# The inverse of a chunked RWKV-7 recurrence: its two groups of heads half a level apart

**Trace summary.** The page is one execution under the profiler, slowest core; times in us unless marked ns, Lnnn a source line. Parts: engine busy times, 40 slices in busy tenths (PEclk is TensorE's granted clock), DMA queues, the critical chain, the costliest instruction groups (busy, mean ns, idle before and its releaser), DMA issues.

```text
span 1542.2 us, 42750 instructions
## 1 busy us (share of the span) xinstructions
PE 1483.5 (96%) x19648; PEld 1073.4 (70%) x19648; DVE 504.8 (33%) x852; ACT 330.9 (21%) x638; POOL 146.9 (10%) x173
## 2 busy tenths in 40 slices
PE   8999999999988888999999999999999999999996
PEld 6778999977988877833656656656556556556564
DVE  3766555466954447512011011110110110110114
ACT  3766444345812223400000000000000000000001
POOL 3331000310014333100000000000000000000010
PEclk9999999999979999999999999999999999999998
DMA  9634455632410002599999999999999999999991
GB/s 267 239 110 137 163 176 179 239 106 83 137 49 4 4 4 97 206 370 406 403 422 406 406 421 404 417 411 407 417 407 409 417 413 404 422 403 410 420 375 50
DMA packets 41378, 432.69 MB, mean 281 GB/s; under 512 B 4919, under 2 KB 5031, under 8 KB 8824
## 3 DMA queue, kind: packets, MB, share of 16 engines
q1 hardware_dynamic: 37672, 417.56, 67.9%
q0 software_dynamic: 3536, 12.51, 2.8%
HBM read 425.95 MB, written 3.87 MB: 279 GB/s over the span
## 4 chain that ended last, share of the span: by engine, by line
PE 71%; DVE 2%; issue 1%; POOL 1%; ACT 1%; ACTq 0%; DVEq 0%
PE PS L1381 56%; PE PS L721 6%; PE PS L1115 4%; PE PS L1126 1%; DVE arena L1833 1%; PE PS L1315 1%; PE PS L766 1%; PE PS L1166 1%; ACT arena L1696 0%; PE PS L1139 0%; POOL z L672 0%; POOL arena L655 0%; DVE z L1833 0%; POOL arena L660 0%; PE PS L1261 0%
## 5 line engine op out<-in xcount | busy, mean ns | idle before, releaser
L1381 PE MATMUL PS<-ring,x_all 128*32 128x448 f32 x3072 | 298.4, 539 | 0.7 <-issue 0.7
L1381 PE MATMUL PS<-arena,x_all 128*32 128x448 f32 x3072 | 298.0, 539 | 0.0
L1381 PEld LDWEIGHTS PS<-arena,x_all 128*32 128x32 f32 x3072 | 153.9, 110 | 135.0 <-issue 135.0
L1381 PEld LDWEIGHTS PS<-ring,x_all 128*32 128x32 f32 x3072 | 154.1, 110 | 132.6 <-issue 130.0
L1833 DVE TENSOR_TENSOR experts<-experts,PS 128x1344 f32<-128x1344 f32 (+1 forms) x33 | 49.9, 1512 | 501.7 <-ACT experts L1746 257.7
L1833 DVE TENSOR_TENSOR w_lo<-ring,w_hi 128x2048 fp32r<-128x2048 f32 x54 | 124.6, 2308 | 88.0 <-PE PS L721 55.6
L1381 PE MATMUL PS<-arena,hid_T 128*32 128x256 f32 x2688 | 151.4, 379 | 0.0
L1381 PE MATMUL PS<-ring,hid_T 128*32 128x256 f32 x2688 | 151.4, 379 | 0.0
L1381 PEld LDWEIGHTS PS<-ring,hid_T 128*32 128x32 f32 x2688 | 104.6, 110 | 44.2 <-issue 2.8
L1381 PEld LDWEIGHTS PS<-arena,hid_T 128*32 128x32 f32 x2688 | 104.7, 110 | 42.2
L1483 ACT ACTIVATE w_hi<-ring 128x2048 fp32r<-128x2048 f32 x53 | 101.4, 1914 | 139.0 <-issue 83.3
(11 more groups left out here) (325 smaller groups left out, 1759.6 us busy)
## 6 DMA issues: line engine op xcount, KB each, us to landing
ring<-in_moe SPq DMA_DIRECT2D x96, 1792.0 KB, 9.5
arena<-in_moe SPq DMA_DIRECT2D x96, 1792.0 KB, 9.3
ring<-in_slabs SPq DMA_DIRECT2D x58, 1024.0 KB, 5.0
expert_rows<-experts POOLq DMA_DIRECT2D x7, 384.0 KB, 8.5
arena<-in_lora POOLq DMA_DIRECT2D x1, 1152.0 KB, 5.4
h<-in_h SPq DMA_DIRECT2D x2, 544.0 KB, 5.7
arena<-bias_lines POOLq DMA_DIRECT2D x1, 1056.0 KB, 21.9
arena<-bias_lines POOLq DMA_DIRECT2D x1, 1040.0 KB, 26.7
```

The lines of the kernel that those rows point to most:

```text
L1381: mm = pe.matmul(out(j, b), x(b), piece, start=first(b), stop=last, skip_group_check=True)
```

**Starting point.**

| what | value |
|---|---|
| median of 3 runs | 1540.28 us (1539.1 to 1541.06) |
| profiled execution, its own time | 1543.95 us |
| profiled execution, span | 1542.2 us |
| TensorE matmuls busy | 1483.5 us, 96% of the span |
| VectorE, ScalarE, GpSimd busy | 504.8, 330.9, 146.9 us |
| HBM traffic over the span | 279 GB/s |
| share of the chain that ended last: TensorE | 71% |

**Task.**

```python
def wkv7_scan(r, w, k, v, a, b):
    ...
    def step(S, inp):
        r_t, w_t, k_t, v_t, a_t, b_t = inp
        sa = jnp.einsum('bhij,bhj->bhi', S, a_t)
        S = S * w_t[:, :, None, :] + sa[..., None] * b_t[:, :, None, :] + v_t[..., None] * k_t[:, :, None, :]
        y = jnp.einsum('bhij,bhj->bhi', S, r_t)
        return S, y

    S0 = jnp.zeros((B, H, N, N), jnp.float32)
    _, ys = lax.scan(step, S0, xs)
    return ys.transpose(1, 0, 2, 3)
...
    y = wkv7_scan(r, decay, k, v, -kk, kk * a)
```

**Patch.** The parts `level` become `even` and `odd` ones. An `even` part does `u` of group 0 for level i and `tu`, `tut` of group 1 for level i - 1; an `odd` part does `u` of group 1 and `tu`, `tut` of group 0, both for level i. `u` of one group and `tu` of the other are issued alternately, head pair by head pair, in one sweep; `tut` follows by itself. After the last level comes one more `even` part. For this the transposed inverse of group 1 (`ttm`) has its halves unswapped, made by eight matmuls of its own (`lt`) and masked on VectorE; `xm` and `x` lie so too, and `sa` becomes a sweep over both groups. VectorE adds `tu` and `tut` separately. The wait for the last inverse moves behind the first product of a chunk, and GpSimd's receptance-key product moves from the part `x` to `sa` (the last one to `s`). The diff is cut where it renames or only adapts a name.

```diff
--- before.py
+++ after.py
@@ -89,30 +89,40 @@
 
     parts = {}
     for c in range(N_CH):
-        more = ["bk"] if c < N_CH - 1 else []
-        parts["first", c] = (halves(["b_ra", "k_ra", "l_v"] + more, c),
-                             halves(["b_ra", "k_ra", "ttm0", "ttm", "tm0", "tm", "vnat"] + more, c))
-        for i in range(len(levels_of(c))):
-            both = ("tu", "tut") if i < len(levels_of(c)) - 1 else ("tut",)
-            parts["level", c, i] = (halves(["u"], c, i) + [(x, c, i, g) for g in range(2) for x in both],
-                                    halves(["otm", "um", "t+"], c, i))
+        more, last = ["bk"] if c < N_CH - 1 else [], len(levels_of(c)) - 1
+        parts["first", c] = (halves(["b_ra", "k_ra"], c) + [("lt", c, 0, 1)] + halves(["l_v"] + more, c),
+                             halves(["b_ra", "k_ra"], c) + [("ttm0", c, 0, 0), ("ttn", c, 0, 1)] +
+                             halves(["ttm", "tm0", "tm", "vnat"] + more, c))
+        for i in range(last + 2):
+            done = [(x, c, i - 1, 1) for x in products_of(c, i - 1)]
+            new = [("u", c, i, 0)] if i <= last else []
+            parts["even", c, i] = (new + done, (halves(["otm"], c, i) + [("um", c, i, 0)] if new else []) +
+                                   [(x + "+", *y) for x, *y in done])
+            if new:
+                done = [(x, c, i, 0) for x in products_of(c, i)]
+                parts["odd", c, i] = ([("u", c, i, 1)] + done, [("um", c, i, 1)] + [(x + "+", *y) for x, *y in done])
         parts["x", c] = halves(["x"], c), halves(["xm"], c)
         parts["sa", c] = halves(["sa"], c), halves(["sam"], c)
         parts["y", c] = halves(["y"], c), halves(["y"], c)
         for i in range(2):
             parts[f"bonus{i}", c] = [("bonus", c, i, 0)], [("bonus", c, i, 0)]
         parts["s", c] = halves(["s"], c), halves(["st0", "st"], c)
-    order = [("first", 0)] + [("level", 0, i) for i in range(len(levels_of(0)))]
+    def inverse(c):
+
+        n = len(levels_of(c))
+        return [[("first", c)]] + [[("even", c, i), ("odd", c, i)] for i in range(n)] + [[("even", c, n)]]
+
+    order = [x for y in inverse(0) for x in y]
     for c in range(N_CH):
         state = [("x", c), ("sa", c)] + ([("y", c)] if c else []) + ([("s", c)] if c < N_CH - 1 else [])
         if c == N_CH - 1:
             state[1:1], state[3:3] = [("bonus0", c)], [("bonus1", c)]
         ahead = []
         if c + 1 < N_CH:
-            ahead = [("first", c + 1)] + [("level", c + 1, i) for i in range(len(levels_of(c + 1)))]
+            ahead = inverse(c + 1)
         while state or ahead:
             if ahead:
-                order.append(ahead.pop(0))
+                order.extend(ahead.pop(0))
             if state:
                 order.append(state.pop(0))
     pe = [x for part in order for x in parts[part][0]]
@@ -649,25 +668,30 @@
                     return masks[:, i:i + 1, 0:n].broadcast_to([P, KC // 2, n])
 
                 if part == "first":
+                    at = (slice(None), slice(0, 4), slice(0, n))
+                    pool.wait_ge(c_dve, DV["b_ra", c, 0, 0])
+                    pool.tensor_tensor(out=ttm[q][at], in0=ltm[q][at], in1=mask("low2T"), op=ALU.mult)\
+                        .then_inc(c_pool, 1)
                     for g in range(2):
                         at = (slice(None), slice(4 * g, 4 * g + 4), slice(0, n))
-                        pool.wait_ge(c_dve, DV["b_ra", c, 0, g])
-                        pool.tensor_tensor(out=ttm[q][at], in0=ltm[q][at], in1=mask("low2T"), op=ALU.mult)\
+                        if g:
+                            pool.wait_ge(c_dve, DV["ttn", c, 0, 1])
+                        else:
+                            pool.wait_ge(c_pool, PV["ttm0", c, 0, 0])
+                        pool.tensor_tensor(out=ttm[q][at], in0=ttm[q][at], in1=mask("eye64"), op=ALU.add)\
                             .then_inc(c_pool, 1)
+                elif part == "even" and level[0] < len(levels_of(c)):
                     for g in range(2):
                         at = (slice(None), slice(4 * g, 4 * g + 4), slice(0, n))
-                        pool.wait_ge(c_pool, PV["ttm0", c, 0, g])
-                        pool.tensor_tensor(out=ttm[q][at], in0=ttm[q][at], in1=mask("eye64"), op=ALU.add)\
-                            .then_inc(c_pool, 1)
-                elif part == "level":
-                    for g in range(2):
-                        at = (slice(None), slice(4 * g, 4 * g + 4), slice(0, n))
+                        if g and level[0] == 0:
+                            pool.wait_ge(c_dve, DV["b_ra", c, 0, 1])
                         if len(levels_done) >= 2:
                             pool.wait_ge(c_pe, PT[("u", *levels_done[-2], g)])
                         pool.tensor_tensor(out=otm[len(levels_done) % 2][at], in0=ltm[q][at],
                                            in1=mask(f"off{LEVELS[level[0]]}"), op=ALU.mult).then_inc(c_pool, 1)
                     levels_done.append((c, level[0]))
-                elif part == "x" and c:
+                if (part, c) in RECEPTANCE_AT:
+                    c, n = RECEPTANCE_AT[part, c], CH
                     at = (slice(None), slice(None), slice(START[c], START[c] + n))
                     pool.tensor_tensor(out=z[at], in0=r_[at], in1=k_[at], op=ALU.mult).then_inc(rk_steps, 1)
                     pool.wait_ge(rk_steps, c)
@@ -1129,14 +1142,13 @@
                         if i == 3 and count:
                             mm.then_inc(c_pe, 1)
 
-            def straight(b, n_out, width, lhsT, rhs, to_tokens):
+            def one_half(b, n_out, width, lhsT, rhs):
 
                 for g in (1, 0):
                     for i in range(4):
                         m = 4 * g + i
                         for p in range(2):
-                            q = half_of_tokens(m, p) if to_tokens else p
-                            mm = pe.matmul(PS[64 * q:64 * q + n_out, b + g, CH * i:CH * i + width],
+                            mm = pe.matmul(PS[64 * p:64 * p + n_out, b + g, CH * i:CH * i + width],
                                            lhsT(m, p), rhs(m, p), start=i == 0, stop=False, skip_group_check=True)
                     if g:
                         mm.then_inc(straight_done, 1)
@@ -1153,6 +1165,9 @@
                     q = half_of_tokens(m, p)
                     return x[64 * q:64 * q + tokens_of(c), m, 0:width]
                 return of_head
+
+            def by_inverse(x, c, width):
+                return lambda m, p: x[64 * p:64 * p + tokens_of(c), m, 0:width]
 
             def with_r_kk(x, c, b):
 
@@ -1181,17 +1197,23 @@
 
             pe.wait_ge(r_kept, 8)
             pe.wait_ge(pre_dve, PRE["st"])
-            levels = 0
             for part, c, *level in order:
                 n, q = tokens_of(c), c % 2
                 last = len(levels_of(c)) - 1
                 if part == "first":
                     A, B, K, V = (rows_of(x, c) for x in (kk, a_, k_, v_))
-                    for g in range(2):
-                        if c:
-                            dv(g, "t+", c - 1, len(levels_of(c - 1)) - 1)
                     with_r_kk(a_, c, 0)
+                    if c:
+                        for g in range(2):
+                            dv(g, "tut+", c - 1, len(levels_of(c - 1)) - 1)
                     with_r_kk(k_, c, 2)
+                    if c >= 2:
+                        dv(0, "st0", c - 2)
+                    for m in range(4, KC):
+                        for p in range(2):
+                            mm = pe.matmul(PS[64 * p:64 * p + CH, 6, 256 + CH * (m - 4):256 + CH * (m - 4) + n],
+                                           B(m, p), by_feature(kk, c)(m, p), start=True, stop=True)
+                    mm.then_inc(c_pe, 1)
                     for g in range(2):
                         dv(g, "b_ra", c)
                     all_heads(0, CH, CH, V, eye64, col=256, count=False)
@@ -1201,45 +1223,67 @@
                             dv(g, "k_ra", c)
                         all_heads(2, CH, CH, B, eye64, count=False)
                         all_heads(2, CH, CH, K, eye64, col=256)
-                elif part == "level":
-                    i = level[0]
-                    ttc = by_token(ttm[q], c, n)
-                    for g in range(2):
-                        dv(g, "otm", c, i)
+                elif part in ("even", "odd"):
+                    i, new = level[0], int(part == "odd")
+                    old, before = 1 - new, level[0] - 1 + new
+                    if i <= last:
+                        dv(new, "otm", c, i)
                         if i:
-                            dv(g, "t+", c, i - 1)
+                            dv(new, "tu+", c, i - 1)
                         else:
-                            dv(g, "vnat", c)
-                        per_head(g, 0, n, n, (by_token(otm[levels % 2], c, n), by_token(tm[q], c, n)))
-                    for g in range(2):
```

(96 more changed lines are left out.)

**Predicted.** The prediction took TensorE to bound the kernel, in the recurrence and in the expert stage after it. Its terms, 17 + 2 + 3 - 2.4, gave about 20 us saved: 1520 us, between 1510 and 1530.

**Outcome.** New time over old: 0.9948, so faster.

The kernel with the change takes 1531.67 us (median, 1531.28 to 1533.36) against 1539.69 us before (1538.7 to 1541.06), a ratio of 0.9948 with a 95% interval of 0.9933 to 0.9964: 8.0 us faster, where about 20 us were forecast and 1510 to 1530 us was the range.

What follows compares the result with a forecast made beforehand.

Steps and rivals of the forecast that it cites:

- The faster sweeps: Recurrence levels: 64 of 96 records go from 38 to 21 ns, 1.1 us in each of 16 levels, 17 us saved.
- Whatever the recurrence gives up should move the end by the same amount: TensorE is busy for most of the recurrence and almost without idle time in the expert stage, so savings reach the end.
- The chain allows it.: Half a level: sweep 0.68 us, add 0.42 us, hand-over about 0.25 us give some 1.35 us; the other product's 0.6 us fits.
- GpSimd's product moved away: Receptance work moved from ahead of the first mask product: about 0.8 us of a 1.74 us wait back, 3 us over four chunks.
- The product behind the inverse: In each of four chunks its 32 records get the fast rate, 0.5 us each, 2 us saved.
- the transposed matrix of the second group: Costs 16 records more a chunk, 0.6 us, together 2.4 us.
- The slower side: Shorter sweeps between hand-overs leave TensorE more gaps and the clock falls: over 40 us more, about 1560 us; chance of slower 0.04.
- The end stage: The expert stage after the recurrence: a TensorE stage with almost no idle time, so the recurrence's savings move the end equally.

Runs made afterwards that it cites:

- the run with matmuls of 16 columns: Changed kernel with u, tu, tut operands read as bfloat16, plus idle 16-column matmuls bringing TensorE's instructions back to the changed kernel's number: 1534.71 us, ratio 0.9973 to the kernel before.
- the four kernels with the same number of instructions: Many 64-column idle matmuls on bfloat16 levels, the changed kernel, its sweeps issued one after the other, 16-column idle matmuls on bfloat16 levels: 1530.55, 1531.67, 1533.48, 1534.71 us.

**Why the prediction was right about the work and wrong about the time.**

**The main cause.** TensorE got through its work sooner, and then waited for instructions. The change took 19.1 us from TensorE's busy time and left the number of its instructions about where it was. In this stretch the instructions arrive at about 3.5 to 4 us for each 256, or 30 ns a matmul with its weight load. A chunk's 912 to 921 matmul records take 27 to 29 us in every kernel that has so many, whether TensorE is busy 19.6 or 24.3 us of that time. Its waits for nothing that the profile shows went from 4.1 to 21.1 us, and of the 23 stalls that make up the 21.1 us all but one lie 256 instructions or a multiple of that apart. Two runs show it. With the paired sweeps issued one after the other in the changed kernel, TensorE was busy 7.4 us longer, these waits fell from 21.1 to 12.2 us, and the kernel took 1.8 us more. With idle matmuls of the same total columns added to a bfloat16 form of the levels, 24 narrow ones in a half level gave 1530.55 us and 6 wide ones 1514.77 us; a chunk went from 912 to 750 records and from 27.2 to 23.3 us, at the same 30 to 31 ns a record.

**The faster sweeps, forecast at 17 us.** The step that failed is to take TensorE's shorter work for shorter time. "Whatever the recurrence gives up should move the end by the same amount" holds for the length of the recurrence, and not for TensorE's busy time in it: the busy time fell by 19.1 us, the recurrence became 9.4 us shorter (207.6 to 198.2 us in the profiled executions). Issuing the two sweeps of a pair alternately instead of one after the other saved 7.4 us of work and 1.8 us of time (1531.67 against 1533.48 us), and the intervals of the two overlap. The amount of work was forecast nearly right, 17 + 2 - 2.4 = 16.6 us in TensorE's own terms, but with some luck: 3.0 us of the 19.1 also come when GpSimd's product alone is moved, and the 38 ns a record of the slow sweeps were read from a row that holds a hand-over and the last record's end. By the starts of the records in the trace, 16 records of a slow sweep took 0.47 us (29 ns each) and 32 of a paired one mostly 0.53 us (17 ns each), which gives about 12 us for this term (an estimate).

**"The chain allows it."** The forecast looked at the hand-overs to ScalarE and VectorE alone, found about 1.35 us for half a level, and took that for the only limit behind the sweeps. Its 0.25 us of hand-over are an estimate that the trace before bears out: TensorE's matmuls ended at 515.75 us, VectorE's add ran from 515.79 to 516.21 us, and TensorE went on at 516.36 us, 0.04 and 0.15 us. The chain is a limit, but one that the kernel did not come down to: with the levels read as bfloat16, which halves their instructions, the kernel took 1513.53 us, and only then did TensorE wait mostly for VectorE's adds (14.5 us). The supply of instructions was missing from the reasoning, though the page before shows small waits for issue in this very stretch, and its chunks of 29.6 us for 897 records, 33 ns each, were close to the limit already.

**GpSimd's product moved away, forecast at 3 us.** The mechanism was right and the size too small. Made alone in the kernel before, this move gave 1534.54 us, 6.2 us less than the 1540.75 us beside it. The forecast took back 0.8 us of each of four waits; the page before has three, 6.4 us together, and all but 0.2 us of that went with the change. The clock behind the waits was overlooked: the sweep of 5.71 us for 128 records, from which the 45 ns a record were read, began right after a wait of 1.74 us in a stretch at 0.70 of the clock, while the same sweep a chunk earlier, behind a wait as long, took 4.27 us at 1.00. Alone this one part gave 6.2 us, where the whole change gave 8.0 us. In the profiled executions the recurrence took 198.7 us with it alone and 198.2 us with the whole change, so the rest of the change gave next to nothing there; the change without this part was not run.

**The product behind the inverse (2 us) and the transposed matrix of the second group (2.4 us the other way).** No run separates them. The second is there, with 3.2 us of busy time for its 64-token matmuls, and it also adds 16 matmul records to each chunk, which matters more where records set the pace.

**The slower side.** The feared fall of the clock did not come: over 446 to 575 us it was granted at 0.95 after, with TensorE busy 98.5 of the 129 us, and at 0.92 before, with 109.5 us. So more gaps and a higher clock went together here, and the run with matmuls of 16 columns was granted 0.70 with TensorE busy 104.9 us: the gaps alone did not set the clock. The end stage behaved as supposed: from its first matmul to the end it took 887.7 us before and 886.5 us after, so what the recurrence became shorter by reached the end.

What stays open: how the 15.8 us between many narrow and few wide matmuls split. In the profiled executions 9.0 us show as busy time (the narrow ones carry more weight loads, 912 against 747 in the chunks above, and the clocks differ a little, 0.85 and 0.89; neither was tested alone), and the waits for issue differ by 3.6 us only (16.8 and 13.2 us). For the supply speak the common pace per record and the four kernels with the same number of instructions, where 12.1 us more work cost 4.2 us of time. Why TensorE goes on only some 2.3 to 2.6 us behind the start of a packet of instructions, no run shows.

**What to carry to other kernels.**

Before making small matmuls faster, divide the length of their stretch by the number of instructions: here the shortest interval between two stalls was 3.3 us for 256 instructions, whole chunks of fp32 matmuls took about 4 us for as many, and of the runs only those with fewer instructions (bfloat16 operands, one record for a matmul instead of two) shortened them clearly, to 23.3 us for 695 and for 750 records. A wait called "issue" in mid-sweep that comes back every 256 instructions, semaphore instructions counted, is the sign. And look for a wait on a side engine at the head of a sweep: moving one GpSimd operation alone gave 6.2 us, the whole rearrangement 8.0 us.

**What was not expected of the hardware.**

The interval between two instruction blocks hardly depended on what TensorE did with them: chunks with 912 to 921 matmul records took 27.2 to 29.4 us at granted clocks from 0.68 to 1.00. And of three waits of 1.7 to 2.9 us for GpSimd two were followed by a sweep in part at the lower clock (0.70 and 0.71, 5.7 and 5.8 us for 128 records in place of 4.3 us), and the third was not (1.00): such a wait can cost more than its length.
